# Keys and values split into high and low parts where they leave PSUM, stored and loaded as parts

## The chip, the cores and the metric

One Trainium2 chip, all 8 NeuronCores, one launch. The cores exchange nothing: each computes keys and values for all 2048 tokens and the output for 256 of them (every eighth row). The metric is the device time of the slowest core in microseconds (us).

## What is computed

One trunk layer on x (2048 x 1024, fp32). Three branches read the same projection of x; each is gated, projected, merged, and a LayerNorm ends the layer.

```python
# A: latent attention, 8 heads, q and k of 64 + 32 rotary columns (the rotary key is shared by the heads)
kv_a = (_rms_norm(c_kv, kv_a_gain) @ w_kv_b).reshape(b, s, 8, 64 + 64)
o_a = softmax_causal(q_full @ k_full.T / sqrt(96)) @ v_a
# B: stick-breaking attention, 8 heads of 64; k_b, v_b straight from x @ w_in
z = q_sb @ k_sb.T / sqrt(64)
A = exp(log_sigmoid(z) + reverse_cumsum(log_sigmoid(-z)) - log_sigmoid(-z))   # strictly causal
o_b = A @ v_sb
# M: cross-attention, 4 heads, into 256 memory tokens
out = layer_norm(alpha * x + (g_a * y_a + g_b * y_b + g_m * y_m) @ w_out)
```

## The kernel before

Every fp32 matrix product is made of two or three fp32r products of a high and a low part: the high part is a copy to fp32r (ScalarE, ACT), the low part is the source minus the high part (VectorE, DVE). Five stages follow one another, each a block that all engines leave together.

1. `project_tokens`: for each of 4 groups n of 512 tokens, keys k_b (4 banks of 128 x 512 in `kps`) and then for each of 4 tiles t of 128 tokens (T = 4n + t) values v_b, latent and rotary key (two banks of 336 columns in `tps`). The keys leave PSUM through ACT (banks 0, 1, line 269) and DVE (banks 2, 3, line 313) into `k_stage`, the values through ACT (line 278) and DVE (line 324) into one of two `v_stage` buffers; SyncE (SP), which issues every DMA of the kernel, stores them in HBM (`kbT` line 183, `vb` line 189). Behind group 1 it issues six loads for the next stage, `early` (line 195), 3.5 MB.
2. `latents_and_q`: for each of 4 groups g, `turn` transposes the latents, `up` makes 8 banks (4 of keys kn, 4 of values va) in three PSUM buffers `ups`, in steps that alternate with the chain that makes q. ACT takes the even banks and DVE the odd ones (`evacuate`, lines 550 and 502) into one of two `stage` buffers; SP stores `knT` (line 405) and `va` (line 407), 1 MB each per group, then `kpT`, the rotary key, and loads head 0's keys into `k_raw` (line 418) before the block ends.
3. `attend` with soft=True, the softmax attention (tiles named mla_), and 4. `attend` with soft=False, the stick-breaking one (tiles named sb_). Both walk through 9 x 10 steps (h, step), which every engine follows in this order: in head h TensorE (PE) makes three score pieces (steps 0, 3, 6), while the weights of head h-1 are transposed (`turn`, steps 0 to 7), split (ACT `high` line 1019, DVE `low` line 1121) and multiplied with the values (`times_v`, steps 2 to 9). In stick-breaking DVE scans each piece (`scan`, line 1115, steps 2, 5, 8) and GpSimd (POOL) weighs it (`weigh`, line 1200). Between these lie parts of projection jobs (`fill`, line 709), whose weights SP loads and ACT and DVE split (lines 670, 676). The head's last DVE instruction is `add_halves` (line 1140).
   Keys and values arrive whole: `load_k` brings a head's 64 rows twice (stick-breaking) or the 64 rows and the rotary rows (softmax) into the one buffer `k_raw`, `load_v` a pair of heads into `v_raw`. In steps 3 to 6 of head h, `split_k` on ACT (line 989) and DVE (lines 1081, 1084) splits four pieces of 512 columns of head h+1; POOL splits a head's values in `split_v` (lines 1191, 1193) before it weighs.
5. `finish`: memory attention, merge, output, LayerNorm.

## Time and profile before

| what | us |
|---|---|
| median of 3 runs | 834.51 |
| lowest, highest run | 830.49, 835.77 |
| span of the profiled execution, slowest core (6) | 842.6 |
| spans of its 8 cores | 824.9 to 842.6 |
| TensorE busy | 715.3 |
| VectorE busy | 462.9 |
| ScalarE busy | 363.7 |
| GpSimd busy | 177.8 |

The runs are timed without the profiler; the profiled execution is one more run, its span goes from the first to the last instruction, and no time of its own beside the span is given. It lies 8.1 us over the median of the runs. All rows are of core 6.

### The profile page before, as it was taken

Reading aid. Unit: us, or ns where it says so; the run is one execution under the profiler, and the core shown is the slowest. Engines: PE = TensorE matmul, PEld = TensorE weight load, DVE = VectorE, ACT = ScalarE, POOL = GpSimd, SP = SyncE. Lnnn points to the kernel's source line nnn. Section 1 sums busy time; section 2 is a strip of 40 time slices with the busy share of each in tenths; the row PEclk is TensorE's granted clock in tenths of the full one; section 3 lists DMA queues with packets and bytes.
Section 4 is the critical chain, followed back from the end, with each engine's and each line's share of the span. In section 5 each row is a group of like instructions: output and inputs, shape, how many; then the busy total and the mean of one; then the engine's idle time right before and its main releaser. Section 6 shows DMA issues by size and latency. Waiting matters only on the chain. (4 is left out here: it accounts for less than half of the span.)

```text
span 842.6 us, 11048 instructions; the slowest of 8 cores (824.9 to 842.6 us)
## 1 busy us (share of the span) xinstructions
PE 715.3 (85%) x4316; PEld 658.4 (78%) x4316; DVE 462.9 (55%) x684; ACT 363.7 (43%) x608; POOL 177.8 (21%) x116
## 2 busy tenths in 40 slices
PE   4999999999969666988988967698977788798894
PEld 3899998998948565978887966687867778798873
DVE  3431120220155524776866556978888965548644
ACT  3331220210134425645656656465655645635332
POOL 0000000000010020040311022855373741002380
PEclk9888988899988777989999988787889889888888
DMA  7742136311106774545363434353542414374341
GB/s 191 218 125 75 53 110 209 88 63 51 39 13 209 272 204 116 150 124 128 99 149 102 125 101 121 103 128 98 138 112 59 121 47 138 138 257 143 100 126 50
DMA packets 47379, 103.09 MB, mean 122 GB/s; under 512 B 3040, under 2 KB 19808, under 8 KB 44768
## 3 DMA queue, kind: packets, MB, share of 16 engines
q1 hardware_dynamic: 47328, 102.39, 41.8%
q8 instruction: 34, 0.56, 0.3%
q14 instruction: 17, 0.14, 0.1%
HBM read 84.03 MB, written 18.35 MB: 121 GB/s over the span
## 5 line engine op out<-in xcount | busy, mean ns | idle before, releaser
L676 DVE TENSOR_TENSOR ring_w_lo<-ring_w_raw,ring_w_hi 128x1024 fp32r<-128x1024 f32 x54 | 78.0, 1445 | 28.8 <-ACT ring_w_hi L670 28.7
L235 PE MATMUL tok_ps<-wt_hi,x_hi 128*128 128x336 f32 x256 | 85.4, 334 | 0.3 <-DVE wt_lo L299 0.3
L237 PE MATMUL tok_ps<-wt_hi,x_lo 128*128 128x336 f32 x256 | 85.4, 334 | 0.0
L236 PE MATMUL tok_ps<-wt_lo,x_hi 128*128 128x336 f32 x256 | 85.3, 333 | 0.0
L1200 POOL TENSOR_TENSOR sb_w<-sb_w,sb_keep 128x1024 f32<-128x1024 f32 x24 | 64.9, 2706 | 92.7 <-DVE sb_keep L1115 92.7
L709 PE MATMUL sb_job_ps<-xo_hi,ring_w_hi 128*128 128x256 f32 x192 | 63.6, 331 | 13.9 <-ACT merge_gates L1037 8.0
L709 PE MATMUL mla_job_ps<-xo_hi,ring_w_hi 128*128 128x256 f32 x160 | 51.0, 318 | 17.6 <-ACT arena_b L1035 9.2
L1115 DVE TENSOR_TENSOR_SCAN sb_keep<-sb_keep 128x1024 f32<-128x1024 f32 x24 | 64.4, 2683 | 1.4 <-ACT sb_w L1005 1.3
L216 PE MATMUL k_ps<-x_hi,wk_hi 128*128 128x512 f32 x128 | 53.1, 415 | 12.3 <-DVE wk_lo L299 12.3
L670 ACT ACTIVATE ring_w_hi<-ring_w_raw 128x1024 fp32r<-128x1024 f32 x54 | 57.0, 1057 | 8.4 <-PE mem_score L1439 4.1
L711 PE MATMUL sb_job_ps<-xo_hi,ring_w_lo 128*128 128x256 f32 x192 | 59.2, 308 | 0.0
L710 PE MATMUL sb_job_ps<-xo_lo,ring_w_hi 128*128 128x256 f32 x192 | 59.2, 308 | 0.0
L324 DVE COPY v_stage<-tok_ps 128x176 f32<-128x176 f32 x16 | 5.5, 342 | 92.0 <-ACT lat_sq L282 92.0
L1019 ACT ACTIVATE sb_wT_hi<-sb_turn 128x256 fp32r<-128x256 f32 (+1 forms) x64 | 31.6, 500 | 56.1 <-PE sb_turn L936 55.9
L936 PE MATMUL sb_turn<-ident,sb_w 128*128 128x128 f32 x192 | 35.4, 298 | 23.1 <-DVE sb_wT_lo L1121 23.1
L709 PEld LDWEIGHTS sb_job_ps<-xo_hi,ring_w_hi 128*128 128x128 f32 x192 | 42.3, 220 | 15.9 <-issue 15.4
L235 PEld LDWEIGHTS tok_ps<-wt_hi,x_hi 128*128 128x128 f32 x256 | 53.2, 208 | 0.8 <-DVE wt_lo L299 0.6
L236 PEld LDWEIGHTS tok_ps<-wt_lo,x_hi 128*128 128x128 f32 x256 | 53.1, 208 | 0.2
L237 PEld LDWEIGHTS tok_ps<-wt_hi,x_lo 128*128 128x128 f32 x256 | 53.1, 207 | 0.0
L217 PE MATMUL k_ps<-x_lo,wk_hi 128*128 128x512 f32 x128 | 52.7, 412 | 0.0
L218 PE MATMUL k_ps<-x_hi,wk_lo 128*128 128x512 f32 x128 | 52.7, 412 | 0.0
L423 POOL MEMSET q_eps<- 128x1 f32 x1 | 0.1, 99 | 236.5 <-POOLq L75 236.5
(294 smaller groups left out, 2118.5 us busy)
## 6 DMA issues: line engine op xcount, KB each, us to landing
ring_w_raw<-in_w_gate SPq DMA_DIRECT2D x24, 512.0 KB, 3.8
ring_w_raw<-in_w_own SPq DMA_DIRECT2D x20, 512.0 KB, 4.9
ring_w_raw<-in_w_last SPq DMA_DIRECT2D x19, 512.0 KB, 4.1
x_raw<-in_xT SPq DMA_DIRECT2D x16, 512.0 KB, 5.1
k_raw<-kbT SPq DMA_DIRECT2D x16, 512.0 KB, 6.7
fin_w_raw<-in_w_last SPq DMA_DIRECT2D x9, 512.0 KB, 4.0
kbT<-kv_w_raw SPq DMA_DIRECT2D x4, 1024.0 KB, 4.1
vb<-v_stage SPq DMA_DIRECT2D x16, 256.0 KB, 2.2
```

What stands on the lines that cost most here:

```text
L216: pe.matmul(kps[b][:], wk_hi[:, k, cols], x_hi[:, u, k], start=(k == 0), stop=False)
L217: pe.matmul(kps[b][:], wk_hi[:, k, cols], x_lo[:, u, k], start=False, stop=False)
L235: pe.matmul(out, x_hi[:, u, k, rows], wt_hi[:, k, cols], start=(k == 0), stop=False)
L236: pe.matmul(out, x_hi[:, u, k, rows], wt_lo[:, k, cols], start=False, stop=False)
L237: mm = pe.matmul(out, x_lo[:, u, k, rows], wt_hi[:, k, cols], start=False, stop=(k == KT - 1))
L670: act.activation(self.parts(u)[0], self.raw[u % self.RAW], ACT.Copy).then_inc(self.high_done, 1)
L676: dve.tensor_tensor(lo, self.raw[u % self.RAW], as_f32(hi), ALU.subtract).then_inc(self.low_done, 1)
L709: pe.matmul(self.bank[:, 0:NQ], wh, xh, start=(k == 0), stop=False)
L710: pe.matmul(self.bank[:, 0:NQ], wh, xl, start=False, stop=False)
L711: mm = pe.matmul(self.bank[:, 0:NQ], wl, xh, start=False, stop=(k == KT - 1))
L1115: dve.tensor_tensor_scan(row, row, row, keep[:, at + WIDE:at + WIDE + 1], ALU.mult, ALU.bypass).then_inc(scanned, 1)
L1200: pool.tensor_tensor(w[u][:, w_cols(s)], w[u][:, w_cols(s)], keep[:, at + 1:at + WIDE + 1], ALU.mult).then_inc(weighted, 1)
```

## The change

- In both producing stages ACT copies each bank's high part and DVE then subtracts it for the low part, every bank by both engines, and both parts are stored: `kbT`, `knT` as [pair of heads, part, 128, 2048], `vb`, `va` as [head, 128, tile, high 64 | low 64], `kpT` as [part, 32, 2048]. The bytes stored double.
- To make room, `v_stage` in the token stage becomes one buffer, the staging of keys and of values in the latents stage one buffer each; the low keys of the token stage take the room in `arena_b` where two of the `early` loads land, so these loads go out behind the last key store, after a wait for it.
- A new class `Heads` holds `k_hi`, `v_two` for both attention stages: each head g of 16 gets its keys as two loads of 64 rows (high and low) and its values in one load of 1 MB that lies contiguous (before: one load of 1 MB for two heads, in pieces of 512 B). `split_k` and `split_v` are gone. The softmax stage loads head 0's keys and four times the rotary key at its start; POOL sets the unused rows to zero there. The keys and first values of stick-breaking are loaded in the softmax stage.

```diff
-        k_stage = w_raw[:].rearrange("p s k f -> p (s k f)")[:, 0:4 * CH].rearrange("p (b s) -> p b s", s=CH)
-        v_stage = c.sb("v_stage", [P, 2, FEAT])
+        k_stage = [w_raw[:].rearrange("p s k f -> p (s k f)")[:, 0:4 * CH].rearrange("p (b s) -> p b s", s=CH
+                                                                                  ).bitcast(F32R),
+                   k_lo_stage.rearrange("p (b s) -> p b s", s=CH).bitcast(F32R)]
+        v_stage = c.sb("v_stage", [P, H, 2 * HD], F32R)
...
-                sp.wait_ge(k_act, 2 * (n + 1))
-                sp.wait_ge(k_dve, 2 * (n + 1))
-                sp.dma_start(kbT[:, n * CH:(n + 1) * CH].rearrange("(b p) s -> p b s", p=P), k_stage
-                             ).then_inc(k_stored, 16)
+                sp.wait_ge(k_low, 4 * (n + 1))
+                for part in range(2):
+                    sp.dma_start(kbT[:, part, :, n * CH:(n + 1) * CH].rearrange("b p s -> p b s"),
+                                 as_f32(k_stage[part])).then_inc(k_stored, 16)
+                if n == NCH - 1:
+                    sp.wait_ge(k_stored, 32 * NCH)
+                    for to, of in early:
+                        sp.dma_start(to, of).then_inc(early_loaded, 16)
                 for t in range(4):
                     T = 4 * n + t
-                    sp.wait_ge(v_act, T + 1)
-                    sp.wait_ge(v_dve, T + 1)
-                    sp.dma_start(vb[T * P:(T + 1) * P], v_stage[:, T % 2]).then_inc(v_stored[T % 2], 16)
+                    sp.wait_ge(v_low, 2 * (T + 1))
+                    sp.dma_start(vb[:, :, T].rearrange("h p f -> p h f"), as_f32(v_stage[:])).then_inc(v_stored, 16)
                     g = 4 * (n + 1) + t + XS
                     if g < NCH * KP:
                         load_x(g)
-                if n == 1:
-                    for to, of in early:
-                        sp.dma_start(to, of).then_inc(early_loaded, 16)
-            sp.wait_ge(k_stored, 16 * NCH)
-            for u in range(2):
-                sp.wait_ge(v_stored[u], 16 * TT // 2)
+            sp.wait_ge(v_stored, 16 * TT)
...
-                    if T >= 2:
-                        act.wait_ge(v_stored[s], 16 * (T // 2))
-                    act.wait_ge(tok_done, 2 * T + 1)
-                    act.activation(v_stage[:, s, 0:TOKH], tps[s][:, 0, 0:TOKH], ACT.Copy).then_inc(v_act, 1)
-                    act.wait_ge(tok_done, 2 * T + 2)
+                    if T:
+                        act.wait_ge(v_stored, 16 * T)
+                    for half in range(2):
+                        act.wait_ge(tok_done, 2 * T + half + 1)
+                        bank, to = v_bank(T, half)
+                        act.activation(value_parts(to, 0), bank, ACT.Copy).then_inc(v_high, 1)
...
-                for b in range(2, 4):
-                    dve.wait_ge(k_done, 4 * n + b + 1)
-                    dve.tensor_copy(k_stage[:, b], kps[b][:]).then_inc(k_dve, 1)
+                    dve.wait_ge(k_stored, 32 * n)
+                for b in range(4):
+                    dve.wait_ge(k_high, 4 * n + b + 1)
+                    dve.tensor_tensor(k_stage[1][:, b], kps[b][:], as_f32(k_stage[0][:, b]), ALU.subtract
+                                      ).then_inc(k_low, 1)
...
-        stage = c.sb("up_stage", [P, 2, 8, CH])
+        c_hi, c_lo = heads.k_hi
+        k_stage = [t[:].rearrange("p t f -> p (t f)").rearrange("p (b s) -> p b s", s=CH) for t in heads.v_two]
+        v_stage = c.sb("up_v_stage", [P, H, 4, 2 * HD], F32R)
...
-                sp.wait_ge(up_act, 4 * (g + 1))
-                sp.wait_ge(up_dve, 4 * (g + 1))
-                sp.dma_start(knT[:, cols].rearrange("(b p) s -> p b s", p=P), stage[:, u, 0:4]
-                             ).then_inc(stored[u], 16)
-                sp.dma_start(va[cols].rearrange("(t p) f -> p t f", p=P), stage[:, u, 4:8]
-                             ).then_inc(stored[u], 16)
-                if g == NCH - 1:
-                    sp.wait_ge(r_copied, NCH)
-                    sp.wait_ge(consts, 3)
-                    sp.dma_start(kpT, kp_s).then_inc(kp_stored, 16)
+                cols = slice(g * CH, (g + 1) * CH)
+                sp.wait_ge(up_low, 8 * g + 4)
+                for part in range(2):
+                    sp.dma_start(knT[:, part, :, cols].rearrange("b p s -> p b s"), as_f32(k_stage[part])
+                                 ).then_inc(k_stored, 16)
                 if g < w.RAW:
                     w.load(sp, g)
-            for u in range(2):
-                sp.wait_ge(stored[u], 16 * NCH)
-            sp.wait_ge(kp_stored, 16)
-            sp.dma_start(k_raw[0:HD], knT[0:HD]).then_inc(k_loaded, 16)
-            sp.wait_ge(k_loaded, 16)
+                if g == NCH - 1:
+                    sp.wait_ge(r_low, NCH)
+                    for part in range(2):
+                        for half in range(2):
+                            at = part * HD + half * ROPE
+                            sp.dma_start(kpT[part, :, half * WIDE:(half + 1) * WIDE],
+                                         kp_room[at:at + ROPE]).then_inc(kp_stored, 16)
+                sp.wait_ge(up_low, 8 * g + 8)
+                sp.dma_start(va[:, :, 4 * g:4 * g + 4].rearrange("h p t f -> p h t f"), as_f32(v_stage[:])
+                             ).then_inc(v_stored, 16)
+            sp.wait_ge(k_stored, 32 * NCH)
+            sp.wait_ge(v_stored, 16 * NCH)
+            sp.wait_ge(kp_stored, 64)
...
-                        pe.wait_ge((up_act, up_dve)[(r - UP) % 2], (r - UP) // 2 + 1)
+                        pe.wait_ge(up_low, r - UP + 1)
...
+            def up_low_parts(g):
+                for r in range(8 * g, 8 * g + 8):
+                    bank, hi, lo = up_bank(r)
+                    if g and r % 8 == 0:
+                        dve.wait_ge(k_stored, 32 * g)
+                    if g and r % 8 == 4:
+                        dve.wait_ge(v_stored, 16 * g)
+                    dve.wait_ge(up_high, r + 1)
+                    dve.tensor_tensor(lo, bank, as_f32(hi), ALU.subtract).then_inc(up_low, 1)
...
+    def load_k(self, sp, g):
+        u, own = g % 2, own_rows(g)
+        if g < H:
+            pairs = [(t[u][own], self.knT[g // 2, part, own]) for part, t in enumerate((self.k_hi, self.k_lo))]
+        else:
+            h = g - H
+            pairs = [(self.k_hi[u][own_rows(part)], self.kbT[h // 2, part, own]) for part in range(2)]
+        for to, of in pairs:
+            sp.dma_start(as_f32(to), of).then_inc(self.k_loaded[u], 16)
+
+    def load_v(self, sp, g):
+        sp.dma_start(as_f32(self.v_two[g % 2][:]), self.v[g // H][g % H]).then_inc(self.v_loaded[g % 2], 16)
...
-            def load_k(h):
-                sp.wait_ge(k_low, KQ * h)
-                for to, of in head_keys(k_raw, kT, kpT, h):
-                    sp.dma_start(to, of).then_inc(k_loaded, 16)
-            def load_v(p):
-                if p:
-                    sp.wait_ge(v_low, 2 * p)
-                sp.dma_start(v_raw, v_pair(v, p)).then_inc(v_loaded, 16)
+            if soft:
+                heads.load_k(sp, 0)
+                for u, at in enumerate((HD, 0)):
+                    for part, t in enumerate((k_hi, k_lo)):
+                        sp.dma_start(as_f32(t[u][at:at + ROPE]), kpT[part]).then_inc(kp_loaded, 16)
             sp.dma_start(mask_raw, mask_in).then_inc(mask_loaded, 16)
...
-            if not v_here:
-                load_v(0)
             for j in range(PRE):
                 fill.load(sp, j + fill.w.RING + fill.w.RAW)
-            load_k(1)
+            if soft:
+                heads.load_k(sp, 1)
+                heads.load_v(sp, 0)
+            heads.load_v(sp, base + 1)
             for h, step, g in steps():
                 for j in fill_ends[g]:
                     fill.load(sp, j + fill.w.RING + fill.w.RAW)
-                if step == K_STEP + KQ - 1 and h + 2 < H:
-                    load_k(h + 2)
-                if step == 6 and h % 2 and h + 1 < H:
-                    load_v((h + 1) // 2)
-                if (h, step) == (H - 1, 0):
-                    sp.wait_ge(k_low, KQ * H)
-                    for to, of in after_k:
-                        sp.dma_start(to, of).then_inc(ahead_loaded, 16)
-                if (h, step) == (H, 0):
-                    sp.wait_ge(v_low, H)
-                    for to, of in after_v:
+                if step == 7 and h < H and base + h + 2 < 2 * H:
+                    sp.wait_ge(scored, 3 * (h + 1))
+                    heads.load_k(sp, base + h + 2)
+                if step == 0 and h >= 2 and base + h < 2 * H:
+                    sp.wait_ge(pv_done, PAIRS * (h - 1))
+                    heads.load_v(sp, base + h)
+                if (h, step) == (1, 0):
+                    for to, of in after:
                         sp.dma_start(to, of).then_inc(ahead_loaded, 16)
...
-            def split_k(h, i):
-                u, cols = h % KBUF, k_cols(i)
-                dve.wait_ge(k_high, KQ * h + i + 1)
-                if soft:
-                    dve.tensor_tensor(k_lo[u][:, cols], k_raw[:, cols], as_f32(k_hi[u][:, cols]), ALU.subtract
-                                      ).then_inc(k_low, 1)
-                else:
-                    dve.tensor_tensor(k_hi[u][HD:, cols], k_raw[HD:, cols], as_f32(k_hi[u][HD:, cols]), ALU.subtract
-                                      ).then_inc(k_low, 1)
...
-            def split_v(h):
-                i = h % 2
-                src = v_raw[:, :, i * HD:(i + 1) * HD]
-                hi = v_two[i][:, :, i * HD:(i + 1) * HD]
-                lo = v_two[i][:, :, (1 - i) * HD:(2 - i) * HD]
-                if h >= 2 or not v_here:
-                    pool.wait_ge(v_loaded, 16 * (h // 2 + (0 if v_here else 1)))
-                if h >= 2:
-                    pool.wait_ge(pv_done, PAIRS * (h - 1))
-                pool.tensor_copy(hi, src).then_inc(v_high, 1)
-                pool.wait_ge(v_high, h + 1)
-                pool.tensor_tensor(lo, src, as_f32(hi), ALU.subtract).then_inc(v_low, 1)
...
-    shapes = dict(kbT=(FEAT, S), vb=(S, FEAT), knT=(FEAT, S), kpT=(HD, S), va=(S, FEAT))
+    shapes = dict(kbT=(H // 2, 2, P, S), vb=(H, P, TT, P), knT=(H // 2, 2, P, S), kpT=(2, ROPE, S), va=(H, P, TT, P))
```

Three places show what moves. SP at the end of the token stage (keys `kbT`, values `vb`, `arena_*` the early loads), before:

```order
37 L183 DMA kbT<-kv_w_raw 128x4x512 [waits k_dve,k_act]
38 L189 DMA vb<-v_stage 128x512 [waits v_dve,v_act]
39 L160 DMA x_raw<-in_xT 128x2x512 [waits x_low]
40 L189 DMA vb<-v_stage 128x512 [waits v_dve,v_act]
41 L160 DMA x_raw<-in_xT 128x2x512 [waits x_low]
42 L189 DMA vb<-v_stage 128x512 [waits v_dve,v_act] x2
43 L183 DMA kbT<-kv_w_raw 128x4x512 [waits k_dve,k_act]
44 L189 DMA vb<-v_stage 128x512 [waits v_dve,v_act] x4
```

and now:

```order
40 L192 DMA kbT<-kv_w_raw 128x4x512 [waits k_low]
41 L192 DMA kbT<-arena_b 128x4x512
42 L197 DMA arena_c<-in_w_kv_up 128x1024 [waits k_stored]
43 L197 DMA arena_b<-in_xoT 128x2048
44 L197 DMA arena_b<-in_w_cq 128x2048
45 L197 DMA arena_a<-in_w_q_up 128x1536
46 L197 DMA arena_c<-in_q_gain 128x256
47 L197 DMA arena_c<-in_cs_own 128x128
48 L201 DMA vb<-v_stage 128x8x128 [waits v_low] x4
```

The last four value stores now stand behind the wait for the key stores and behind the six loads.

DVE in the latents stage, group 0 and the steps behind it, now (before, four COPY of line 502 stood in place of the eight rows of line 647):

```order
161 L594 TENSOR_TENSOR xo_lo<-arena_b,xo_hi 128x2048
162 L594 TENSOR_TENSOR cq_w_lo<-arena_b,cq_w_hi 128x2048
163 L647 TENSOR_TENSOR v_two<-up_ps,v_two 128x512 x4
164 L647 TENSOR_TENSOR up_v_stage<-up_ps,up_v_stage 128x8x64 x4
165 L594 TENSOR_TENSOR wq_lo<-arena_a,wq_hi 128x1536
```

Each bank is now read by ACT and then by DVE before PE may write its buffer again.

DVE in head 3 of stick-breaking (sb_wT_lo: transposed weights of the head before; sb_keep: scan; ring_w_lo: weights of a projection job; sb_k_hi: keys of the next head), before:

```order
379 L1121 TENSOR_TENSOR sb_wT_lo<-sb_turn,sb_wT_hi 128x2x128 x3
380 L1115 SCALAR_TENSOR_TENSOR sb_keep<-sb_keep 128x1024
381 L1121 TENSOR_TENSOR sb_wT_lo<-sb_turn,sb_wT_hi 128x2x128
382 L1084 TENSOR_TENSOR sb_k_hi<-k_raw,sb_k_hi 64x512
383 L1121 TENSOR_TENSOR sb_wT_lo<-sb_turn,sb_wT_hi 128x512
384 L676 TENSOR_TENSOR ring_w_lo<-ring_w_raw,ring_w_hi 128x1024
385 L1084 TENSOR_TENSOR sb_k_hi<-k_raw,sb_k_hi 64x512
386 L1121 TENSOR_TENSOR sb_wT_lo<-sb_turn,sb_wT_hi 128x512
387 L1115 SCALAR_TENSOR_TENSOR sb_keep<-sb_keep 128x1024
```

and now:

```order
364 L1146 TENSOR_TENSOR sb_wT_lo<-sb_turn,sb_wT_hi 128x2x128 x3
365 L1140 SCALAR_TENSOR_TENSOR sb_keep<-sb_keep 128x1024
366 L1146 TENSOR_TENSOR sb_wT_lo<-sb_turn,sb_wT_hi 128x2x128
367 L1146 TENSOR_TENSOR sb_wT_lo<-sb_turn,sb_wT_hi 128x512
368 L717 TENSOR_TENSOR ring_w_lo<-ring_w_raw,ring_w_hi 128x1024
```

Four instructions of DVE (and four of ACT, two of POOL) per head are gone; the rest keeps its order.

## Rows read from the trace of the kernel before

**Rows 1.** Head of the page.

```profile
span 842.6 us, 11048 instructions; the slowest of 8 cores (824.9 to 842.6 us)
```

**Rows 2.** Windows, one for each stage: busy us of engines, clock, DMA share, GB/s.

```profile
core 6: us, PE busy (x) PEld busy (x) DVE busy (x) ACT busy (x) POOL busy (x), PEclk, DMA share, GB/s
0.00:239.00 239.00, 222.41 (x1152) 205.40 (x1153) 53.24 (x144) 50.29 (x99) 0.84 (x9) 0.90 0.36 109
239.00:298.70 59.70, 45.52 (x220) 38.06 (x220) 33.85 (x58) 25.22 (x44) 3.60 (x3) 0.80 0.53 176
298.70:490.80 192.10, 164.09 (x1136) 151.84 (x1137) 121.60 (x212) 108.50 (x192) 35.02 (x25) 0.93 0.50 133
490.80:723.40 232.60, 184.19 (x1168) 169.92 (x1168) 182.71 (x156) 132.72 (x206) 108.47 (x50) 0.85 0.38 104
```

**Rows 3.** Timeline of SP: first and last of six early loads, last token stores.

```profile
128.81 0.49 SPq L195 DMA_DIRECT2D arena_c<-in_w_kv_up  x1
...
132.83 0.65 SPq L195 DMA_DIRECT2D arena_c<-in_cs_own  x1
...
205.40 0.37 SPq L183 DMA_DIRECT2D kbT<-kv_w_raw  x1
213.65 22.61 SPq L189 DMA_DIRECT2D vb<-v_stage  x4
```

**Rows 4.** DMA issues: tensor, count, KB each, median us from issue to landing.

```profile
kbT<-kv_w_raw SPq DMA_DIRECT2D x4, 1024.0 KB, 4.1
...
arena_c<-in_cs_own SPq DMA_DIRECT2D x1, 64.0 KB, 12.5
```

**Rows 5.** Timeline of SP in the latents stage: first store, last load.

```profile
254.57 0.37 SPq L405 DMA_DIRECT2D knT<-up_stage  x1
...
293.36 0.46 SPq L418 DMA_DIRECT2D k_raw<-knT  x1
```

**Rows 6.** Windows in which DMA is busy: three of stores, one of loads.

```profile
276.00:280.00 4.00, 4.00 (x18) 3.42 (x18) 2.58 (x12) 1.70 (x5) 0.00 (x0) 0.81 1.03 390
284.00:288.00 4.00, 1.42 (x8) 1.07 (x6) 3.83 (x12) 1.57 (x5) 0.00 (x0) 0.89 0.83 307
288.00:292.00 4.00, 2.73 (x16) 2.43 (x16) 1.44 (x4) 1.60 (x3) 0.00 (x0) 0.73 1.06 322
316.00:320.00 4.00, 0.00 (x0) 0.00 (x0) 0.00 (x0) 0.00 (x0) 1.93 (x1) 0.64 0.89 195
```

**Rows 7.** Group of DVE's copies out of `ups`: busy us, mean ns, idle before.

```profile
L502 DVE COPY up_stage<-up_ps 128x512 f32<-128x512 f32 x16 | 10.9, 689 | 10.1 <-PE up_ps L97 10.0
```

**Rows 8.** Windows of softmax: heads 2 to 6, then head 7.

```profile
350.70:452.90 102.20, 89.93 (x618) 82.36 (x616) 72.00 (x129) 59.55 (x108) 22.63 (x15) 0.95 0.52 131
452.90:469.80 16.90, 15.70 (x119) 14.48 (x116) 11.93 (x22) 12.19 (x24) 4.16 (x3) 1.00 0.27 71
```

**Rows 9.** Windows of stick-breaking: heads 2 to 6, then head 7.

```profile
554.90:674.90 120.00, 98.14 (x615) 89.58 (x614) 103.14 (x91) 71.02 (x116) 65.07 (x30) 0.86 0.44 113
674.90:700.90 26.00, 20.52 (x138) 18.94 (x137) 17.01 (x15) 12.87 (x21) 10.18 (x6) 0.86 0.09 31
```

**Rows 10.** Group of DVE's key splits in stick-breaking, 550.9 to 600 us.

```profile
L1084 DVE TENSOR_TENSOR sb_k_hi<-k_raw,sb_k_hi 64x512 fp32r<-64x512 f32 x8 | 11.1, 1382 | 0.2
```

**Rows 11.** Timeline of POOL and DVE in head 7 of stick-breaking.

```profile
679.01 2.40 POOL L1193 TENSOR_TENSOR sb_v_two<-arena_c,sb_v_two 128x1024 fp32r<-128x1024 f32 x1
...
679.49 4.06 DVE L1115 TENSOR_TENSOR_SCAN sb_keep<-sb_keep 128x1024 f32<-128x1024 f32 x1
...
687.84 2.34 DVE L1115 TENSOR_TENSOR_SCAN sb_keep<-sb_keep 128x1024 f32<-128x1024 f32 x1
```

**Rows 12.** Timeline of PE in head 7 of stick-breaking: idle before, releaser.

```profile
683.93 0.66 PE L936 MATMUL sb_turn<-ident,sb_w 128*128 128x128 f32 x4 [2.13 <-DVE sb_wT_lo L1121]
```

**Rows 13.** Waits of ACT's key splits for their loads: total us, times, longest.

```profile
ACT mla_k_hi L989 <- DMA k_raw<-knT: 17.8, 3, 12.2
...
ACT sb_k_hi L989 <- DMA k_raw<-kbT: 5.8, 1, 5.8
```

246 lines of the change are left out of this document (126 added, 120 removed).

## The prediction

> **What bounds the kernel now.** I read the windows by stage first, then the timeline of SP, then windows head by head. The span of the profiled execution is 842.6 us [rows 1]. Its stages [rows 2] differ. In the token stage (239 us) PE is busy for 222 us: whatever ACT and DVE do there is hidden as long as a PSUM buffer comes free in time. In the latents stage (60 us) PE is busy for 46 us and DMA is at 0.53; the block cannot end before its last store has landed. In softmax (192 us) PE has 164 us and DVE 122 us of work: mostly PE, with gaps. In stick-breaking (233 us) PE has 184 us at a clock of 0.85 and DVE 183 us: neither is full, each waits for the other, step by step. The last stage is not touched. The change takes work away from the third and fourth stage and puts bytes and dependences into the first two, so it is four sums with different signs.
>
> **Token stage.** ACT and DVE gain some instructions on each tile, which lie beside PE. The new cost is the order on SP. Before, the early loads went out at 128.81 us, behind group 1, and the last of them, issued at 132.83, landed 12.5 us later, at 145.3 [rows 3, 4]: 3.5 MB in 16.5 us, with nothing hurrying. Now they go out after the last key stores. Those are issued at about 206 (205.40 before [rows 3], plus the subtraction of the last bank); one of 1 MB takes 4.1 us to land [rows 4], two take about 7, so SP passes its wait at 213. The early loads then hold the queue until 213 + 16.5 = 229.5. The store of tile 12, which is ready at 213.65 [rows 3], is issued behind them and lands at about 231.5. Behind it wait, on ACT and DVE, the evacuation of tile 13, since there is one `v_stage` now, and behind this PE's tile 15, which needs tile 13's PSUM buffer. Tiles are 7.4 us apart (four stores in 22.61 us, the last of 0.33 [rows 3]). So tile 13 would be read at about 221 and tile 15 begin at 228; now the reading of tile 13 is over at about 233.5, PE stands still for 5.5 to 6 us, and the end of the stage moves by that and by about 2 us more for the larger last store and one more subtraction ahead of it. I take +8. Ends: 0 if the store is not held behind the loads, +14 if the key stores and the loads are slower by a quarter. The early loads are then still there in time for the next stage. For tiles 0 to 12 the store of 0.5 MB has 7.4 us and hides nothing worse than the first half of a tile.
>
> **Latents stage.** Stores were 8.4 MB for keys and values and 0.5 MB for `kpT`; they become 16.8 and 0.5, and 1.0 MB of ring weights goes through the same queue: 18.4 MB. The first store went out at 254.57 [rows 5] and goes out at about the same time, since four of eight banks now suffice for it. From then on there is always a store ready or nearly so: DVE needs 0.69 us for a bank [rows 7], all 32 banks now (22 us instead of 11), ACT and DVE follow each other on three buffers, and both keys and values have one staging buffer, so each group waits for the store of the group before. So the queue sets the pace. Its rate in three windows with stores in flight was 390, 307 and 322 GB/s, mean 340 [rows 6]. 18.4 MB at 340 GB/s are 54 us: 254.6 + 54 + 1.5 for the landing = 310. Before, the last DMA (head 0's keys, which now move to the next stage) was issued at 293.36 [rows 5] and the block ended some 4 us later, at 297.4. I take +12. Ends: +5, where the chain of splits and of q alone would end if stores ran at 390; +27, at 257 GB/s.
>
> The Trainium skill (HBM Reference, Specifications) gives about 358 GB/s to each of two cores that stream at once; 18.4 MB at that rate would be 51 us and the term +9, an estimate from that page. The windows of this trace lie on both sides of it.
>
> **Start of softmax.** Before, ACT stood for 12.2 us on head 1's keys [rows 13], and this stall goes: nothing on ACT waits for keys any more. In its place the first score now waits for head 0's keys and the rotary rows, 2.1 MB ahead of the mask on the queue. All of these loads fill 64 partitions or fewer. The window in which only such loads were in flight shows 195 GB/s [rows 6]: 10.8 us, then mask and weights. The first score starts some 7 to 8 us later than before, the stall of 12.2 us behind it is gone, but head 1's keys and two heads' values (3 MB) stand ahead of the weights of the projection jobs, which ACT waits for. I take 0, ends -5 and +5.
>
> The Trainium skill (SBUF — State Buffer, Door 1: The DMA port swizzle) says that 64 partitions reach only 8 of 16 ports, about 196 GB/s for 1 MB, and that two such transfers do not add up. This speaks against head loads by halves, and the trace agrees with its 195. If such loads ran at the 340 GB/s of the stores, the term would be -5.
>
> **Softmax heads.** Heads 2 to 6 took 102.20 us, 20.4 each; head 7, which has no next head to split keys for, took 16.90 [rows 8]. It has fewer matmuls (119 against 618/5 = 124), worth 0.6 us. So a head without key splits is shorter by 2.9 us: ACT and DVE answer PE's transposes sooner. Six heads (1 to 6) still have the splits: -17. Ends -21 (3.5 each) and -8 (half, if head 7 was favoured by a clock of 1.00 against 0.95).
>
> **Start of stick-breaking.** ACT waited 5.8 us for head 1's keys [rows 13]; they are there now. The four splits ahead of the first score lie beside PE's first two jobs. -6, ends -8 and 0.
>
> **Stick-breaking heads.** Here the same test says something else: heads 2 to 6 took 120.00/5 = 24.0 us, head 7, without key splits, 26.0 [rows 9], with 138 matmuls against 123. So the splits alone were not what held it. What held it is to be seen in the timeline: while POOL split the values (2.40 us from 679.01), DVE's scan took 4.06 us instead of 2.34 [rows 11]; DVE's next answer was late, PE stood for 2.13 us [rows 12]. The change takes away both: 4 splits of 1.38 us [rows 10] of DVE's 103.14/5 = 20.6 us a head, which leaves 15.1, and POOL's. A stick-breaking head is then like a softmax head before: DVE 15.1 against 72.00/5 = 14.4, PE 98.14/5 = 19.6 at clock 0.86 against 18.0 at 0.95 [rows 8, 9]. That one took 20.4; by PE's work in the ratio 19.6 to 18.0 it is 22.2; I take the middle, 21.3, which is 2.7 less than 24.0, for seven heads: -19. Ends: 0 (the test of head 7 taken at its word) and -27 (20.2 us a head).
>
> **The sum.** +8 +12 +0 -17 -6 -19 = -22. From the profiled span of 842.6 this is 820.6; the profiled execution lies 8.1 us over the median of the runs shown, so the median goes from 834.5 to 812.5. All low ends give 834.5 + 0 + 5 - 5 - 21 - 8 - 27 = 778, all high ends 834.5 + 14 + 27 + 5 - 8 = 872; they do not come together.
>
> **Rivals.**
> - Slower: the latents stage runs at the speed of its stores, and these are slower than I think, for eight cores now write twice as much at once. At 195 GB/s, the lowest rate with DMA busy [rows 6], 18.4 MB take 94 us, the term is +52 and the time 852. It decides from 242 GB/s down, where the term is the +34 that eats up the rest of the sum. For it: DMA share was already 1.03 to 1.06 in two of the windows, so the engines were full. Against it: the rates there, 322 to 390. Chance 0.10.
> - Stick-breaking heads stay as long as they are, because the turn from PE to ACT to DVE and back is what takes the time: -19 becomes -1, 830.5, no change that can be told. For it: head 7's 26.0 us. Against: its stretched scan. Chance 0.14.
> - PE becomes the bound of both attention stages, at 20.2 us a head in stick-breaking (-27), and the early loads cost nothing (0): 834.5 + 0 + 12 - 17 - 6 - 27 = 796.5. For it: PE's clock was lower where it had gaps (0.85 against 0.93 [rows 2]), and gaps are what goes. Chance 0.20.
> - My forecast: 0.50. Other mixtures, such as a value store in the token stage that is late for every tile: 0.06.
>
> Faster by over 1% (under 826, about what a measurement of this kernel can tell from no change) are the forecast, PE as the bound and some of the rest: 0.77. Within 1%: 0.14. Slower: 0.09. The range leaves out the slow stores and the best mixtures: 794 to 838.
>
> **What would show it.** In the token stage PE should stand still once, for 5 to 6 us, before the last tile, and the block should end at about 247. In the latents stage the queue should be busy almost without a break from its first store, the block 70 to 72 us long, and DVE and ACT wait for stores. In softmax a head should take 17 to 18 us; in stick-breaking 21 to 22, scans always 2.3 us except beside `weigh`. I am wrong if the latents stage is longer than 85 us, if no stall stands before tile 15, or if stick-breaking heads keep their 24 us.

## The result and the profile after

The changed kernel takes 806.84 us (median of 4 runs, 806.27 to 807.75) beside 832.50 us for the kernel before: ratio 0.970, 95% interval 0.969 to 0.972. That is faster than the 812.5 us predicted, inside the range. The sum came out nearly right from terms that did not, which is luck: the stage in which the latents are made and softmax came out 17 us worse than forecast together, stick-breaking 22 us better.

```profile
span 805.0 us, 10895 instructions; the slowest of 8 cores (791.7 to 805.0 us)
## 1 busy us (share of the span) xinstructions
PE 676.3 (84%) x4316; PEld 620.2 (77%) x4316; DVE 415.5 (52%) x660; ACT 348.1 (43%) x588; POOL 114.2 (14%) x87
```

PE has the same work as before and is busy 39 us less on the slowest core (715.3 before); part of this is the clock, as the stages will show. The windows by stage on the slowest core, which answer to [rows 2] (busy us and count per engine, then clock, share of DMA, GB/s):

```profile
0.00:238.50 238.50, 210.94 (x1152) 194.25 (x1153) 66.11 (x168) 57.97 (x123) 0.82 (x8) 0.98 0.54 144
238.50:319.80 81.30, 50.43 (x220) 39.64 (x221) 43.74 (x74) 35.68 (x64) 1.85 (x3) 0.81 0.78 226
319.80:499.60 179.80, 158.09 (x1137) 146.68 (x1137) 95.86 (x180) 91.43 (x159) 12.89 (x12) 0.96 0.63 182
499.60:687.70 188.10, 162.12 (x1168) 151.14 (x1168) 138.27 (x126) 117.47 (x176) 68.66 (x34) 0.95 0.48 146
```

In some executions, whatever the kernel, the cores of one die run at a lower granted clock and take longer; these are left out of the medians here, and in the profiled execution of before cores 4 to 7 were such (0.881 against 0.905, 1.2% longer), mostly in the token stage (239 us on core 6; 229.9 on core 2). So from here on stages of before are means over cores 0 to 3, and those of all other kernels means over all 8. A stage runs from its first PE instruction to the first of the next one; what follows stick-breaking is the last stage, to the end of the span.

| stage | before | after | difference | predicted |
|---|---|---|---|---|
| token | 228.8 | 233.6 | +4.8 | +8 |
| latents | 60.2 | 79.8 | +19.6 | +12 |
| softmax | 189.2 | 181.7 | -7.5 | 0 - 17 = -17 |
| stick-breaking | 235.5 | 188.2 | -47.3 | -6 - 19 = -25 |
| last | 115.9 | 115.7 | -0.2 | 0 |
| mean span | 829.6 | 799.0 | -30.6 | -22 |

The difference of -30.6 is about 5 us too large. Later executions of before have a mean span of 824, and where the 5 us lie can be seen: between 120 and 200 us PE is busy without a break in both kernels, yet on cores 0 to 3 of before the clock was 0.96, and 1.00 on all cores of the changed kernel. Core 2 of before, then core 1 after:

```profile
120.00:200.00 80.00, 80.00 (x417) 72.13 (x416) 12.90 (x43) 11.31 (x27) 0.00 (x0) 0.96 0.33 104
```

```profile
120.00:200.00 80.00, 80.00 (x432) 72.43 (x431) 18.11 (x52) 15.21 (x37) 0.00 (x0) 1.00 0.33 99
```

So the token stage of before is about 5 us shorter at a like clock (an estimate, 829.6 - 824), and the +4.8 is rather +10. The last stage, 115.9 and 115.7, shows nothing of the kind.

**Token stage.** The timeline of SP (start, duration, instruction) shows the order that the prediction worked out:

```profile
197.31 0.51 SPq L192 DMA_DIRECT2D kbT<-arena_b  x1
205.71 0.34 SPq L197 DMA_DIRECT2D arena_c<-in_w_kv_up  x1
...
208.37 0.59 SPq L197 DMA_DIRECT2D arena_c<-in_cs_own  x1
209.00 25.72 SPq L201 DMA_DIRECT2D vb<-v_stage  x4
```

Compare [rows 3]: the early loads went out at 129 us, now at 206, right ahead of tile 12's value store. The waits of the stage's last 43 us (total, times, longest):

```profile
ACT v_stage L290 <- DMA vb<-v_stage: 24.7, 3, 18.0
...
PE tok_ps L242 <- DVE arena_a L354: 6.5, 1, 6.5
```

ACT waits 18 us for the store, and behind it PE stands still once, 6.5 us. Over the eight cores this one stall is 2.8 to 6.5 us, mean 4.9. It costs more than its length. Core 6 before the stall, in it, and twice behind it:

```profile
211.00:214.00 3.00, 3.00 (x22) 3.00 (x21) 0.00 (x0) 0.00 (x0) 0.00 (x0) 1.00 1.02 341
220.00:223.00 3.00, 0.00 (x0) 0.00 (x0) 0.66 (x2) 1.17 (x5) 0.00 (x0) 0.66 0.07 19
223.00:226.00 3.00, 2.00 (x7) 2.03 (x8) 0.85 (x7) 0.04 (x1) 0.00 (x0) 0.50 0.58 175
226.00:229.00 3.00, 3.00 (x16) 3.00 (x16) 1.51 (x8) 1.21 (x5) 0.00 (x0) 0.70 0.10 32
```

The clock has fallen to 0.50 (1.2 GHz) when PE goes on, and the first matmuls behind the stall take 286 ns each (7 in 2.00 us) instead of 136 (22 in 3.00). Cores 0 and 2, with stalls of 2.8 and 2.9 us behind which the clock was still 1.00, need 227.6 us for the stage, core 6 needs 238.5.

**Latents stage.** One window, from the first store to the last landing:

```profile
254.00:318.00 64.00, 41.35 (x188) 32.67 (x186) 32.88 (x63) 26.04 (x52) 0.00 (x0) 0.85 0.99 287
```

The DMA share is 0.99: the queue is full almost without a break, as predicted, but at 287 GB/s and not at the 340 taken from three windows of 4 us [rows 6]. 287 GB/s times 64 us are the 18.4 MB of the prediction; at 340 they would have been 54 us. Single windows of 4 us in this stretch lie between 179 and 374 GB/s at shares near 1, so a mean over a few of them says little. The Trainium skill (HBM Reference, Specifications) gives about 358 GB/s for each of two cores that stream at once; this stretch, of which most is stores, stays 20% below that.

**Heads.** Softmax heads 2 to 6 and head 7, then stick-breaking heads 2 to 6 and head 7, to be read beside [rows 8] and [rows 9]:

```profile
372.15:461.71 89.56, 84.91 (x618) 78.25 (x616) 54.26 (x109) 48.88 (x88) 3.65 (x5) 1.00 0.54 162
461.71:478.62 16.91, 15.69 (x119) 14.48 (x117) 11.27 (x22) 12.21 (x24) 0.74 (x1) 1.00 0.77 204
551.55:643.46 91.91, 83.76 (x625) 77.71 (x623) 73.06 (x72) 61.00 (x97) 39.20 (x20) 1.00 0.55 165
643.46:663.41 19.95, 16.01 (x125) 14.83 (x123) 15.43 (x14) 12.44 (x20) 6.73 (x4) 1.00 0.29 101
```

A softmax head takes 17.9 us (20.4 before), a stick-breaking head 18.4 (24.0). Look at PE in the latter: 625 matmuls in 83.76 us are 134 ns each; 615 in 98.14 [rows 9] were 160 ns. The clock is 1.00 and was 0.86. At 160 ns these matmuls would take 99.7 us. So of the 28 us that five heads lost only half are gaps that closed, from 22 us (120.00 - 98.14) to 8 (91.91 - 83.76); the other half (98.14 - 83.76) is that PE now ran at the higher of its two clock levels (2.4 GHz) throughout, and before at the lower one (1.2 GHz) for part of the time. PE's waits in these heads:

```profile
PE sb_turn L982 <- DVE sb_wT_lo L1146: 3.8, 6, 1.7
PE sb_job_ps L750 <- ACT arena_c L1076: 1.4, 1, 1.4
PE sb_o L999 <- DVE sb_wT_lo L1146: 1.3, 3, 0.4
```

and the same on core 2 of the kernel before:

```profile
PE sb_turn L936 <- DVE sb_wT_lo L1121: 11.8, 9, 3.0
PE sb_o L953 <- DVE sb_wT_lo L1121: 10.0, 5, 5.6
```

It was DVE's low half of the turned weights that PE waited for, 21.8 us in five heads; now 5.1.

The 47 us of stick-breaking lie in three places: up to the end of head 1 it takes 51.8 us instead of 65.1, heads 2 to 6 take 92.1 instead of 120.5, and head 7 takes 20.0 instead of 26.0.

### The profile page after: what moved, and what is told of

The parts are those of the page before. It is cut to its first block and busy times, and to the rows that moved or that the text cites. A ratio compares the mean times of both kernels' runs of the same rounds, so it can differ in the third digit from the quotient of the medians.

```text
span 805.0 us, 10895 instructions; the slowest of 8 cores (791.7 to 805.0 us)
## 1 busy us (share of the span) xinstructions
PE 676.3 (84%) x4316; PEld 620.2 (77%) x4316; DVE 415.5 (52%) x660; ACT 348.1 (43%) x588; POOL 114.2 (14%) x87
## 5 line engine op out<-in xcount | busy, mean ns | idle before, releaser
L242 PE MATMUL tok_ps<-wt_hi,x_hi 128*128 128x320 f32 (+1 forms) x256 | 82.6, 323 | 10.2 <-DVE arena_a L354 6.5
L244 PE MATMUL tok_ps<-wt_hi,x_lo 128*128 128x320 f32 (+1 forms) x256 | 82.0, 320 | 0.0
L243 PE MATMUL tok_ps<-wt_lo,x_hi 128*128 128x320 f32 (+1 forms) x256 | 81.9, 320 | 0.0
L1207 POOL TENSOR_TENSOR sb_w<-sb_w,sb_keep 128x1024 f32<-128x1024 f32 x24 | 57.3, 2389 | 101.5 <-DVE sb_keep L1140 101.4
L242 PEld LDWEIGHTS tok_ps<-wt_hi,x_hi 128*128 128x128 f32 x256 | 49.3, 192 | 11.1 <-DVE v_stage L341 6.7
L1146 DVE TENSOR_TENSOR mla_wT_lo<-mla_turn,mla_wT_hi 128x256 fp32r<-128x256 f32 (+1 forms) x64 | 34.8, 554 | 41.6 <-ACT mla_wT_hi L1058 41.2
L341 DVE TENSOR_TENSOR v_stage<-tok_ps,v_stage 128x320 fp32r<-128x320 f32 (+1 forms) x32 | 13.2, 424 | 78.7 <-ACT v_stage L290 54.9
L290 ACT ACTIVATE v_stage<-tok_ps 128x320 fp32r<-128x320 f32 (+1 forms) x32 | 11.9, 384 | 88.1 <-DMA vb<-v_stage 56.8
L243 PEld LDWEIGHTS tok_ps<-wt_lo,x_hi 128*128 128x128 f32 x256 | 49.5, 193 | 0.2
L244 PEld LDWEIGHTS tok_ps<-wt_hi,x_lo 128*128 128x128 f32 x256 | 49.3, 193 | 0.0
```

The source lines that it names most:

```text
L242: pe.matmul(out, x_hi[:, u, k, rows], wt_hi[:, k, cols], start=(k == 0), stop=False)
L243: pe.matmul(out, x_hi[:, u, k, rows], wt_lo[:, k, cols], start=False, stop=False)
L244: mm = pe.matmul(out, x_lo[:, u, k, rows], wt_hi[:, k, cols], start=False, stop=(k == KT - 1))
L1207: pool.tensor_tensor(w[u][:, w_cols(s)], w[u][:, w_cols(s)], keep[:, at + 1:at + WIDE + 1], ALU.mult).then_inc(weighted, 1)
```

## Experiments

The question was which part of the removed work had made DVE late, and what the first two stages paid for.

### The removed work given back, part by part

Into the changed kernel go operations of the old sizes, on data in unused room, in both attention stages. Nothing reads their results; they only stand in their engine's queue. For POOL, per head:

```diff
+                    pool.tensor_copy(junk_v, from_v).then_inc(j_high, 1)
+                    pool.wait_ge(j_high, h + 1)
+                    pool.tensor_tensor(junk_v, from_v, junk_v, ALU.subtract
+                                       ).then_inc(j_low, 1)
```

> The changed kernel, with POOL given back two operations a head of the size of the old value split (copy and subtraction, 128x16x64, from x_hi into unused room), in both attention stages; nothing waits for them but POOL itself. The outputs are the reference's. Stick-breaking heads 2 to 6 take 18.4 us each in the changed kernel and took 24.0 before; softmax heads 17.9 and 20.4. Theory A (POOL's work on the shared memory stretches DVE's scans): stick-breaking heads go to 21 us or more (half of the 5.6 us or more comes back), scans beside POOL's copy reach 4 us, +18 to +25 us in all; softmax heads up by less than 0.5 us. Theory B (the key splits in DVE's and ACT's queues were what cost): stick-breaking heads stay within 0.7 us of 18.4, the whole within 6 us of the changed kernel. Theory C (neither, the waits for loads and their shape): the same as B.

For the keys, in each of the steps 3 to 6 of a head:

```diff
+                        act.activation(junk_k, from_k, ACT.Copy).then_inc(j_act, 1)
...
+                        dve.wait_ge(j_act, 4 * h + step - 2)
...
+                        at = 0 if soft else HD
+                        dve.tensor_tensor(junk_k2[at:], from_k[at:], from_k2[at:], ALU.subtract).then_inc(j_dve, 1)
```

> The changed kernel, with four ACT copies of 128x512 and four DVE subtractions (128x512 in softmax, 64x512 in stick-breaking) a head given back in steps 3 to 6, from x_hi and x_lo into unused room, in both attention stages; nothing waits for them. Theory A (POOL): stick-breaking heads stay within 1 us of 18.4; softmax heads go up 1.5 to 2.5 us of the 2.5 that they lost, as there the key splits were the only thing that ended on PE's path. Theory B (key splits): stick-breaking heads 22 us or more, softmax heads 20.4, the whole +35 us or more. Theory C (waits for loads): both stages within 0.7 us a head of the changed kernel.

> Both of the former: POOL's two operations and the four splits a head on ACT and DVE, on data in unused room. Theory A and B: stick-breaking heads 23 to 24.5 us, softmax heads 20 to 20.5, attention stages as long as before the change, the whole at about 806.8 + 17 + 39 = 860 us. If the two costs overlap (each hides in the other's gap), both_back gains less than the sum of pool_back and keys_back; if DVE becomes the bound, it costs more than the sum. Theory C (the loads of raw keys and values and the waits for them cost, not the engines' work): heads stay under 20 us in stick-breaking, the whole under 825 us.

Then only ACT's line, only DVE's line, and DVE's line in steps 3 and 4 alone:

> The changed kernel with ACT's four 128x512 copies a head alone given back in both attention stages (keys_back without the DVE part, which cost 37 us with both). Theory A (DVE's queue is what counts: in stick-breaking DVE has scans, subtractions and weight splits in one queue, and the low half that PE waits for stands behind them): act_back within 5 us of the changed kernel, 806.8, stick-breaking heads under 19 us. Theory B (ACT's copies count, as PE's transposes wait for ACT first): 820 us or more, stick-breaking heads 20 us or more.

> The changed kernel with DVE's four subtractions a head alone given back (128x512 in softmax, 64x512 in stick-breaking), with no wait on ACT. Theory A: 830 us or more, stick-breaking heads 21 us or more and PE's mean granted clock in these heads falls from 1.00 to 0.93 or less. Theory B: under 820 us. If each of the two alone costs under 12 us, the 37 us of keys_back come from the chain of both (copy, then subtraction behind it).

> dve_back with two of its four subtractions a head (steps 3 and 4, none beside a scan of step 5), in both stages. Theory A1 (every microsecond in DVE's queue costs): half of dve_back's 38 us, 822 to 828 us. Theory A2 (a threshold: up to a point DVE's work hides in PE's time, and past it PE gets gaps and then a lower clock as well): 806 to 816 us, stick-breaking heads under 19.5 us at a clock of 0.97 or more.

What was measured (us; stages as above; "head" is the mean of stick-breaking heads 2 to 6 on one core, core 2 for before, "clock" the granted clock in them, "DVE" DVE's busy time in these five heads):

| kernel | median | ratio to before, interval | softmax | stick-breaking | head | clock | DVE |
|---|---|---|---|---|---|---|---|
| after | 806.8 | 0.970, 0.969 to 0.972 | 181.7 | 188.2 | 18.4 | 1.00 | 73.1 |
| act_back | 811.4 | 0.976, 0.973 to 0.979 | 182.4 | 191.1 | 18.5 | 1.00 | 73.7 |
| pool_back | 819.8 | 0.986, 0.982 to 0.990 | 184.9 | 196.1 | 19.4 | 0.98 | 79.9 |
| dve_half | 828.6 | 0.996, 0.994 to 0.999 | 186.3 | 204.2 | 21.5 | 0.92 | 84.5 |
| keys_back | 845.1 | 1.017, 1.014 to 1.020 | 188.1 | 218.1 | 23.3 | 0.91 | 97.6 |
| dve_back | 844.8 | 1.016, 1.013 to 1.019 | 187.5 | 219.6 | 23.8 | 0.89 | 97.4 |
| both_back | 860.6 | 1.036, 1.034 to 1.037 | 192.2 | 229.3 | 24.2 | 0.89 | 101.4 |
| before | 832.5 | 1 | 189.2 | 235.5 | 24.0 | 0.86 | 103.2 |

Three things follow. DVE's four subtractions alone cost what the whole key split costs (844.8 and 845.1), ACT's copies 5 us, POOL's value split 13 us. The two nearly add up (38 + 13 against 54). And with both given back the heads take as long as before, so within the heads the gain is the engines' work. Theory C, that it was only the waits for raw loads, has fallen. The theory that I held going in, that POOL's split was the main cost in stick-breaking, has fallen too: it predicted 21 us or more a head for pool_back, and it is 19.4 (19.4 to 20.1 over the cores). Its rival, which wanted no more than 0.7 us a head and 6 us in all, is not met either: POOL's split has a price, a third of that of DVE's. The row of five heads with DVE's subtractions and that with POOL's work:

```profile
560.82:679.97 119.15, 97.09 (x630) 88.06 (x628) 97.42 (x91) 61.40 (x98) 36.24 (x20) 0.89 0.42 126
```

```profile
564.60:661.82 97.22, 85.19 (x618) 78.54 (x616) 79.89 (x71) 62.18 (x97) 62.03 (x29) 0.98 0.52 155
```

dve_half: I expected half of 38 us if every microsecond in DVE's queue costs, and less than 10 us if there is a threshold. It cost 21.8 us, so there is no free share: at 80% busy in five heads (73 of 92 us) DVE is already on the path now and then, as PE's 5.1 us of waits for it show.

Stick-breaking takes 229.3 us in both_back and 235.5 before. Most of these 6 us lie ahead of head 2: up to the end of head 1 both_back takes 60.2 us, before 65.1. There ACT waited for raw keys (`k_raw<-kbT`) 7.4, 2.8, 6.0 and 7.8 us on cores 0 to 3 of before, a wait that both_back does not have. Nor does it have the four splits ahead of the first score. So about 5 us of the gain of 47 are these two together, the wait for loads among them; no run separates them.

Another 3 us in the mean are head 7, which takes 25.8 to 26.2 us on cores 0 to 3 of before and 26.0 on five cores of both_back, but 18.7 on the other three (3, 6 and 7). The same kernel shows both, so they can be compared. Head 7 of both_back and its second scan on core 0, then on core 3:

```profile
690.49:716.53 26.04, 20.70 (x138) 19.10 (x137) 16.88 (x14) 12.85 (x21) 10.17 (x6) 0.85 0.23 84
```

```profile
695.17 3.97 DVE L1151 TENSOR_TENSOR_SCAN sb_keep<-sb_keep 128x1024 f32<-128x1024 f32 x1
```

```profile
690.56:709.27 18.71, 16.02 (x125) 14.83 (x123) 14.40 (x15) 12.45 (x20) 14.79 (x6) 1.00 0.32 112
```

```profile
693.01 2.61 DVE L1151 TENSOR_TENSOR_SCAN sb_keep<-sb_keep 128x1024 f32<-128x1024 f32 x1
```

On core 0 POOL's subtraction (694.60 to 696.99) came first and the scan took 3.97 us; on core 3 the scan came first, and POOL's copy (693.54) took 2.92 us instead of 1.04. With the scan caught, head 7 has 138 matmuls at a clock of 0.85, as before the change; with the scan ahead, 125 at 1.00. All five cores with 26 us have the scan at 3.95 to 4.01 us, the three others at 2.6. Which of the two goes first is decided by some 2 us of phase.

### Why a subtraction of 64x512 costs so much: its neighbour on POOL

The timeline of dve_back, DVE and then POOL, in one stick-breaking head:

```profile
602.07 0.66 DVE L1153 TENSOR_TENSOR sb_wT_lo<-sb_turn,sb_wT_hi 128x512 fp32r<-128x512 f32 x1
602.77 2.01 DVE L1194 TENSOR_TENSOR sb_junk<-xo_hi,xo_lo 64x512 f32<-64x512 f32 x1
604.81 0.69 DVE L1153 TENSOR_TENSOR sb_wT_lo<-sb_turn,sb_wT_hi 128x512 fp32r<-128x512 f32 x1
```

```profile
602.24 2.00 POOL L1219 TENSOR_TENSOR sb_w<-sb_w,sb_keep 128x1024 f32<-128x1024 f32 x1 [7.02 <-DVE sb_keep L1147]
```

POOL's `weigh` runs from 602.24 to 604.24. The subtraction, which takes 0.7 us where POOL is idle, starts inside it and ends 0.54 us after it: it waited for POOL to end. The low half of the next turn starts only then, and PE stood 1.34 us for it. The Trainium skill (SBUF — State Buffer, Who interferes with whom) says that a DVE instruction with two SBUF inputs contends with a GpSimd instruction that reads SBUF, that the shared port pair is an exclusive lock, and that issue order decides who blocks; these rows agree, 2.01 us instead of 0.7. The low half with one input in PSUM that ran from 602.07, for half a microsecond beside `weigh`, took 0.66 us and was not touched. To test it, the same four subtractions go to where POOL is idle, ahead of the scans:

```diff
+                    if not soft and step in (5, 8) and h + 1 < H:
...
+                        for to in (junk_k, junk_k2):
+                            dve.tensor_tensor(to[HD:], from_k[HD:], from_k2[HD:], ALU.subtract).then_inc(j_dve, 1)
```

> dve_back with the four 64x512 subtractions of a stick-breaking head moved to where POOL is idle: two directly ahead of the scan of step 5, two directly ahead of that of step 8 (softmax as in dve_back). In dve_back such a subtraction at 602.77 us took 2.01 us, from within POOL's weigh (602.24, 2.00 us) to 0.54 us past its end, and PE then waited 1.34 us for DVE; the mean of the twenty was 1.27 us. Theory A3 (the price of the key splits is a clash with POOL's weigh, not DVE's own time): their mean falls to 0.7 us or less, a stick-breaking head takes 20.5 us or less instead of 23.8, the whole 815 to 828 us (dve_back 845.1). Theory A1 (DVE's queue, whatever the place): the mean falls, but heads stay over 22 us, the whole at 835 us or more.

Groups of these subtractions (count, busy us, mean ns, idle before) in five heads of dve_back and of dve_placed:

```profile
L1194 DVE TENSOR_TENSOR sb_junk<-xo_hi,xo_lo 64x512 f32<-64x512 f32 x20 | 25.3, 1267 | 0.6
```

```profile
L1195 DVE TENSOR_TENSOR sb_junk<-xo_hi,xo_lo 64x512 f32<-64x512 f32 x20 | 15.1, 796 | 0.3
```

dve_placed takes 830.0 us (ratio 0.999, 0.996 to 1.001). Its heads take 20.4 to 20.5 us on six cores and 21.0 and 21.1 on the other two (105.16 in five on core 1, clock 0.94), its stick-breaking stage 204.0 us; dve_back had 219.6, after 188.2. So of the 31 us that the subtractions cost there, moving them won back half. That this half is the clash with `weigh` is what their durations say (10 us less in five heads); but the move also took them out from between the low halves that PE waits for, and no run separates the two. The other half is their own time in the queue. Neither theory holds alone: the mean of 0.80 us missed the 0.7 of A3 and the whole its 828, while A1 wanted 22 us a head and 835 in all.

### The token stage: the early loads

```diff
...
+                    if T == TT - 3:
+                        sp.dma_start(*early[1]).then_inc(early_loaded, 16)
+                if n == 1:
+                    for i, (to, of) in enumerate(early):
+                        if i != 1:
+                            sp.dma_start(to, of).then_inc(early_loaded, 16)
```

> The changed kernel, with five of the six early loads issued behind group 1 as before the change, and only x of the own tokens (1 MB, whose place is the stage of the low key parts) after the value store of tile 13. Theory A (the value store of tile 12 stands behind 3.5 MB of early loads on the queue): PE's stall of about 6 us before tile 15 goes, the token stage is 5 to 6 us shorter on the cores that had it, the whole 4 to 6 us shorter (about 802 us). Theory B (the stores themselves are slow there, or another stage gives it back: the x load is late for its split in the next stage): the stall stays at 4 us or more, or the whole is within 1.5 us of the changed kernel.

It takes 798.1 us, ratio 0.961 (0.959 to 0.963). The wait of PE before tile 15 is in the trace no more, the token stage is 226.3 us instead of 233.6. Theory A, with 7 us where 5 to 6 were expected: the stall of 4.9 and the slow matmuls behind it. The larger and more frequent stores of the stage cost little by themselves: 226.3 stands beside some 224 of before at a like clock.

### The latents stage: bytes or waits

Only the high part of the keys is stored, and read twice by the loads of heads:

```diff
-                for part in range(2):
+                for part in range(1):
                     sp.dma_start(knT[:, part, :, cols].rearrange("b p s -> p b s"), as_f32(k_stage[part])
```

> The changed kernel without the stores of the low parts of the softmax keys (4.2 of the 18.4 MB that the latents stage moves); the head loads read the high part in their place, so the low product of the scores is left out in effect. Theory A (the queue's bytes set the latents stage, 287 GB/s in it): the stage is 13 to 16 us shorter on every core, 64 to 68 us instead of 80, the whole at 791 to 795 us. Theory B (the single staging buffers and the chain of waits between PE, ACT, DVE and the stores set it): the stage is at most 7 us shorter, the whole at 799 us or more.

The stage is 69.9 us on average instead of 79.8, the whole 800.8 (ratio 0.961, 0.958 to 0.965). The window of its stores:

```profile
252.00:307.00 55.00, 41.11 (x189) 32.62 (x187) 33.05 (x63) 26.91 (x53) 0.00 (x0) 0.86 0.84 258
```

9.9 us for 4.2 MB lies between the two theories (13 to 16, and at most 7), and the whole is where the second had it, at 799 or more. With 14.2 MB the queue is no longer full (share 0.84): bytes set the stage at 18.4 MB, and some 10 us below that something else takes over. That this is the chain of banks and single staging buffers is likely, for ACT, DVE and PE wait for one another and for stores there, but not shown.

### The start of softmax

```diff
+            sp.dma_start(mask_raw, mask_in).then_inc(mask_loaded, 16)
+            if fill.first == 0:
+                for u in range(fill.w.RAW):
+                    fill.load(sp, fill.w.RING + u)
             if soft:
                 heads.load_k(sp, 0)
...
```

> early_early, and at the start of softmax the mask and two ring weights issued ahead of head 0's keys and the rotary rows. Theory A (ACT's wait of 9.5 us for mask and weights behind 2.1 MB of half-width loads holds the first scores' freeing and the first jobs): 2 to 6 us shorter than early_early (798.1), so 792 to 796 us. Theory B (the first score needs keys and mask alike, so their order changes nothing): within 1.5 us of 798.1. It could be longer by 1 to 3 us, if the keys land later and nothing else was late.

800.9 us, ratio 0.963 (0.960 to 0.965) against early_early's 0.961 (0.959 to 0.963): no gain, and with overlapping intervals no loss that can be told. ACT's wait is replaced by one of PE, 10.6 us for `k_lo<-kpT` before the first score. Theory A has fallen; the 2.8 us more are past B's 1.5 and within the 1 to 3 that it might have cost.

### The change for stick-breaking alone

The table of stages says that parts pay 47 us in stick-breaking, and in softmax 7.5 for 19.6 us of stores. So `kbT` and `vb` are kept as parts, with the early loads as in early_early, and the latents stage and softmax go back to raw keys and values, with the copies of both engines and two staging buffers as before:

```diff
-                attend(nc, True, heads, kpT, qT_hi, qT_lo, None, a["mask_soft"], ident, [], blocks_c[:, 8:], og, gates,
+                attend_raw(nc, True, knT, kpT, va, qT_hi, qT_lo, None, a["mask_soft"], ident, k_raw, v_raw, heads,
```

(`attend_raw` is the softmax form of before, with k_hi and v_two shared with stick-breaking.)

> The change made for stick-breaking alone: kbT and vb are stored and loaded as parts as in early_early (early loads ahead of the last stores), while the latents stage stores raw keys and values (8.9 MB) and softmax splits them head by head on ACT, DVE and POOL, as in the kernel before; head 0's raw keys are loaded at the start of softmax, and the first stick-breaking keys and values at its end as parts. Theory A (parts pay where DVE's queue holds PE, in stick-breaking: 46 us; in softmax they pay 8 to 10 us and cost 20 us in the latents stage): token stage 226 us, latents 58 to 62, softmax 188 to 193, stick-breaking 187 to 192, finish 116: 783 us, 778 to 790, so 10 to 20 us less than early_early (798.1). Theory B (the 20 us of the latents stage are not of the stores, or the softmax splits push something else late): 795 us or more.

It takes 790.2 us, ratio 0.950 (0.946 to 0.954): faster than all others here, its interval clear of that of early_early. Its stages are 226.3, 53.2, 198.2 and 188.3 us. The windows of latents, softmax and stick-breaking on one core:

```profile
224.70:277.40 52.70, 44.41 (x221) 36.70 (x221) 33.65 (x58) 25.37 (x44) 3.65 (x4) 0.86 0.56 190
277.40:472.20 194.80, 163.52 (x1136) 151.66 (x1136) 123.09 (x212) 108.45 (x191) 36.27 (x24) 0.93 0.54 141
472.20:659.30 187.10, 161.18 (x1168) 150.18 (x1168) 138.31 (x126) 117.46 (x176) 68.69 (x34) 0.96 0.50 147
```

Latents and softmax together are 251.4 us, about as before the change (249.4) and 10 us less than in the changed kernel (261.5). The load of head 0's raw keys now stands at the start of softmax (ACT waits 13.7 and 8.5 us there), which is why the one is shorter and the other longer than expected. Theory A, just past the 790 at its end. The stages add up to 666 us, as expected, and the mean span is 781.5 us; but the cores lie 772.7 to 789.5 us apart and the time is that of the slowest, which my 783 us left out.

## Why the prediction was right and where it was wrong

- **Token stage, +8, measured +4.8, at a like clock about +10.** The mechanism was right: the order on SP, the store of tile 12, one stall before the last tile, and early_early takes it away. The stall was 4.9 us in the mean over the cores, 6.0 to 6.5 on four, 2.8 to 3.5 on three. What the sum left out is the clock behind the stall.
- **Latents stage, +12, measured +19.6.** The term was mis-sized by the rate: 340 GB/s from three windows of 4 us, 287 over the stage. no_low_store shows that the bytes set the pace at this size. The rival of slow stores had the right direction; it decided from 242 GB/s down. The upper end of the term does not follow from its rate: 18.4 MB at 257 GB/s are 72 us, which makes +30 and not +27.
- **Start of softmax, 0, and its heads, -17, together measured -7.5.** Heads 2 to 6 fell by 2.5 us each (102.20 to 89.56; 2.3 against core 2's 100.87) instead of 2.9; POOL had a share in this that the step did not see, keys_back restores 6.4 us of the stage and pool_back 3.2. The larger miss is ahead of them. Up to the end of head 1 the stage takes 52.4 us instead of 48.8 (core 2 of before). For this stretch the forecast was 2.9 us less than before (head 1's share of the 17). There PE stands 8.6 us before a score, and ACT waits 9.5 us for weights that are loaded behind the 2.1 MB of keys:

```profile
ACT ring_w_hi L711 <- DMA ring_w_raw<-in_w_own: 12.2, 2, 9.5
...
PE mla_score L965 <- ACT mla_ident_r L1086: 8.6, 1, 8.6
```

- **Start of stick-breaking, -6, and heads, -19, measured -47.3.** The start came out near its 6: the wait for head 1's keys and the four splits ahead of the first score were worth about 5 us. The step that failed is that of the heads. "So the splits alone were not what held it" was read from head 7, which had no next head to split for and yet took 26.0 us [rows 9]. The conclusion was wrong: keys_back shows that the splits cost 4.9 of the 5.6 us a head. Head 7 was slow for a reason of its own, the scan caught behind POOL's value split [rows 11]: both_back has cores with the scan caught (26.0 us) and not caught (18.7). I took it for the cause in all heads; pool_back gives 1.0 us a head for it (1.0 to 1.7 over the cores). And the size: I carried PE's 19.6 us a head over from before, at a clock of 0.86, into the new sum, so that 20.2 was the lowest end. Without the gaps PE needs 16.8 us a head at a clock of 1.00. The third rival said that the clock would rise, but priced it at 20.2 too. Head 0, which also splits for the head behind it, the sum had at nothing: from both_back to after, heads 0 and 1 together gained 8 us (60.2 to 51.8).
- **The sum.** -22 predicted, -25.7 measured in the medians. The stages give -30.6 because the profiled execution of before was 5 us long in its token stage. Misses of +7.6 (latents), +9.5 (softmax) and -22.3 (stick-breaking) nearly cancelled. The forecast of 21 to 22 us a stick-breaking head was not met; PE as the bound, given 0.20, is nearer to what the trace shows: 18.4 us a head, 91% of them PE busy. That rival's other half, early loads that cost nothing, did not come.

## What to carry to other kernels

Where PE, ACT and DVE hand work round step by step, as here, DVE's spare 20% was not free: look which of its instructions have both inputs in SBUF and stand beside one of POOL, and move or remove these first. Price a removed gap twice, once as the gap and once as the clock at which the matmuls around it ran. And weigh precomputed parts per consumer: they double the bytes of the stage that stores them, which here paid for stick-breaking, whose producer had idle DMA, and not for softmax, whose producer was bound by its stores.
